# A recurrence's preparation in another order: squares on VectorE, length sums between decay products, three products on GpSimd, a buffer of its own for the turned values

## The edit

Five edits, all in `rwkv_prepare` but for the buffer:

- The squares of kk are two VectorE products (kk, kk) behind the kk products; ScalarE goes from tanh straight to the sigmoids.
- TensorE issues one length sum behind each low-rank product from the ninth on, and the other eight behind the last; 5 warming matmuls behind the fourth product in place of 14, none in place of 8, 2 in place of 6.
- The turned values go to a new buffer `rw_vt`; `r_read` and ScalarE's wait for it are gone.
- GpSimd, behind its eight instructions, makes k-hat times k (2048 columns, `kh_made`), the two halves of kk times exponential (each behind its exponential and its spread lengths, `normed`), and the two halves of r times exponential. VectorE waits for `kh_made` before r times k-hat, then makes the spread products, kk times a, and the remaining halves.
- The r-k sums and the bonus use bank 4 and wait for the first spread product instead of the first gate.

```diff
--- before.py
+++ after.py
@@ -2192,11 +2192,12 @@
...
+                    vt = sb("rw_vt", [P, RC, S], on=on2)
...
-                        rwkv_prepare(on3, lora, r, k, v, w_da, w_g, qr, bh, kh, kk, carry, bonus, gate)
+                        rwkv_prepare(on3, lora, r, k, v, vt, w_da, w_g, qr, bh, kh, kk, carry, bonus, gate)
                     with ExitStack() as on3:
-                        rwkv_chunks(on3, flat(v), flat(r), flat(k), gate, bonus, qr, bh, kh, flat(kk), carry)
+                        rwkv_chunks(on3, flat(v), flat(vt), flat(k), gate, bonus, qr, bh, kh, flat(kk), carry)
...
-            v_tok = r[:, :, :].rearrange("p c s -> p (c s)").rearrange("p (n c f) -> p n c f", n=CH, c=RC)
+            v_tok = vt[:, :, :].rearrange("p c s -> p (c s)").rearrange("p (n c f) -> p n c f", n=CH, c=RC)
...
@@ -2248,22 +2250,28 @@
...
+                    sums_left = [(t, c) for t in range(NT) for c in range(RC)]
+
+                    def add_lengths(count):
+                        for t, c in sums_left[:count]:
+                            mm = pe.matmul(ps[:, 4, t * RH + 2 * c:t * RH + 2 * c + 2], tmp[:, c, t * P:(t + 1) * P],
+                                           c_("headsel"), start=True, stop=True)
+                        del sums_left[:count]
+                        return mm
...
                     for j in range(2 * RC):
                         c, which = divmod(j, 2)
-                        if j == 4:
-                            keep_warm(pe, 14)
                         lo = which * LORA
                         if j >= 4:
                             pe.wait_ge(up_out, j - 3)
                         pe.matmul(ps[:, j % 4, 0:S], w_da[lo:lo + LORA, c * P:(c + 1) * P], lora[lo:lo + LORA, 0, :],
                                   start=True, stop=True).then_inc(up, 1)
-                    keep_warm(pe, 8)
-                    pe.wait_ge(squared, 2)
-                    for t in range(NT):
-                        for c in range(RC):
-                            mm = pe.matmul(ps[:, 4, t * RH + 2 * c:t * RH + 2 * c + 2], tmp[:, c, t * P:(t + 1) * P],
-                                           c_("headsel"), start=True, stop=True)
-                    mm.then_inc(lengths, 1)
+                        if j == 3:
+                            keep_warm(pe, 5)
+                        if j >= 8:
+                            pe.wait_ge(squared, 2)
+                            add_lengths(1)
+                    add_lengths(len(sums_left)).then_inc(lengths, 1)
...
-                    keep_warm(pe, 6)
...
-                    pe.wait_ge(gate_out, 1)
+                    pe.wait_ge(normed, 1)
                     for n in range(CH):
                         for c in range(RC):
                             for hp in range(2):
-                                mm = pe.matmul(ps[head(hp), 0, n * RC + c:n * RC + c + 1], k[head(hp), c, tok(n)],
+                                mm = pe.matmul(ps[head(hp), 4, n * RC + c:n * RC + c + 1], k[head(hp), c, tok(n)],
...
-                    for h in range(2):
-                        act.wait_ge(kk_made, h + 1)
-                        act.activation(part(tmp, h), part(kk, h), ACT.Square).then_inc(squared, 1)
                     act.activation(lora[:, 1, :], lora[:, 1, :], ACT.Sigmoid)
...
-                    act.wait_ge(r_read, 1)
...
-                    act.activation(bonus[:, :, :], ps[:, 0, 0:CH * RC].rearrange("p (n c) -> p n c", n=CH), ACT.Copy)
...
+                    for h in range(2):
+                        dve.wait_ge(kk_made, h + 1)
+                        dve.tensor_tensor(part(tmp, h), part(kk, h), part(kk, h), ALU.mult).then_inc(squared, 1)
...
-                    dve.wait_ge(khat, 1)
-                    chain(dve.tensor_tensor(kh[:, :, :], kh[:, :, :], k[:, :, :], ALU.mult))
+                    dve.wait_ge(kh_made, 1)
                     dve.tensor_tensor(k[:, :, :], r[:, :, :], kh[:, :, :], ALU.mult).then_inc(rk_made, 1)
-                    dve.wait_ge(rk_made, 1)
-                    for h in range(2):
-                        dve.wait_ge(exps, 3 * h + 3)
-                        r_ = units(qr, h)[:, :, CT:]
-                        dve.tensor_tensor(part(kh, h), part(kh, h), part(tmp, h), ALU.mult)
-                        last = dve.tensor_tensor(r_, r_, chunks(r, h), ALU.mult)
-                    last.then_inc(r_read, 1)
                     for b in range(4):
                         dve.wait_ge(spread, b + 1)
                         both = kk[:, 2 * b:2 * b + 2, :]
-                        chain(dve.tensor_tensor(both, both, ps[:, 4 + b].rearrange("p (c s) -> p c s", c=2), ALU.mult))
+                        dve.tensor_tensor(both, both, ps[:, 4 + b].rearrange("p (c s) -> p c s", c=2), ALU.mult)\
+                            .then_inc(normed, 1)
+                    dve.wait_ge(normed, 4)
                     chain(dve.tensor_tensor(bh[:, :, :], kk[:, :, :], aa[:, :, :], ALU.mult))
+                    dve.wait_ge(rk_made, 1)
                     for h in range(2):
+                        dve.wait_ge(exps, 3 * h + 1)
+                        dve.tensor_tensor(part(kh, h), part(kh, h), part(tmp, h), ALU.mult)
                         dve.tensor_tensor(part(bh, h), part(bh, h), part(tmp, h), ALU.mult)
-                        q_ = units(qr, h)[:, :, 0:CT]
-                        dve.tensor_tensor(q_, q_, chunks(kk, h), ALU.mult)
...
@@ -2386,6 +2388,17 @@
                         last = pool.tensor_scalar(kh[:, c, :], aa[:, c, :], col("k_a", c), keep[:, c:c + 1],
                                                   ALU.mult, ALU.add)
                     last.then_inc(khat, 1)
+                    pool.wait_ge(khat, 1)
+                    pool.tensor_tensor(kh[:, :, :], kh[:, :, :], k[:, :, :], ALU.mult).then_inc(kh_made, 1)
+                    for h in range(2):
+                        pool.wait_ge(exps, 3 * h + 2)
+                        pool.wait_ge(normed, 2 * (h + 1))
+                        q_ = units(qr, h)[:, :, 0:CT]
+                        pool.tensor_tensor(q_, q_, chunks(kk, h), ALU.mult)
+                    for h in range(2):
+                        pool.wait_ge(exps, 3 * h + 3)
+                        r_ = units(qr, h)[:, :, CT:]
+                        pool.tensor_tensor(r_, r_, chunks(r, h), ALU.mult)
```

More of the change, by code:

```diff
@@ L2217, in rwkv, with rwkv_prepare @@
                 project("up_rwkv", unit["up_rwkv"], None, by_a, pair=pair, turned_in=turned_in)
-        def rwkv_prepare(on, lora, r, k, v, w_da, w_g, qr, bh, kh, kk, carry, bonus, gate):
+        def rwkv_prepare(on, lora, r, k, v, vt, w_da, w_g, qr, bh, kh, kk, carry, bonus, gate):
             dec = sb("rw_dec", [P, RC, S], on=on)
@@ L2232, in rwkv_prepare @@
                                                   "inverted", "spread", "khat", "centred", "exps", "chain_v", "chain_p"))
-            v_turned, v_out, r_read, rk_made, gated, gate_out, weighed = \
-                (sem("rw_" + n) for n in ("v_turned", "v_out", "r_read", "rk_made", "gated", "gate_out", "weighed"))
+            v_turned, v_out, kh_made, rk_made, normed, gated, gate_out, weighed = \
+                (sem("rw_" + n) for n in ("v_turned", "v_out", "kh_made", "rk_made", "normed", "gated", "gate_out",
+                                          "weighed"))
             head = lambda hp: slice(hp * HD, (hp + 1) * HD)
@@ L2273, in _ @@
                         mm.then_inc(v_turned, 1)
-                    keep_warm(pe, 6)
+                    keep_warm(pe, 2, 7)
                     pe.wait_ge(inverted, 1)
@@ L2331, in _ @@
                     act.wait_ge(weighed, 1)
-                    act.activation(bonus[:, :, :], ps[:, 0, 0:CH * RC].rearrange("p (n c) -> p n c", n=CH), ACT.Copy)
+                    act.activation(bonus[:, :, :], ps[:, 4, 0:CH * RC].rearrange("p (n c) -> p n c", n=CH), ACT.Copy)
                 @block.vector
```

## What the kernel has to compute

```python
r, k, v, zw, za, zg = jnp.split(u, RWKV_SPLITS, axis=-1)
w = -jax.nn.softplus(-(w0 + jnp.tanh(zw) @ w_decay)) - 0.5
decay = jnp.exp(-jnp.exp(w.astype(f32)))
a = jax.nn.sigmoid(a0 + za @ w_a)
g = jax.nn.sigmoid(zg) @ w_g
kk = heads(k * k_k)
kk = kk / jnp.maximum(jnp.sqrt(jnp.sum(kk * kk, axis=-1, keepdims=True)), 1e-12)
k = k * (1.0 + (a - 1.0) * k_a)
...
bonus = jnp.sum(r_h * k_h * r_k, axis=-1, keepdims=True) * v_h
```

## Where the time went without the edit

| | |
|---|---|
| median of 3 runs | 1768.52 us (1767.68 to 1768.96) |
| the profiled execution, its own time | 1769.61 us |
| its span, first to last instruction | 1767.7 us, 31041 instructions |
| granted TensorE clock, mean | 0.981 |
| PE / DVE / ACT / POOL busy, share of the span | 93% / 52% / 34% / 2% |
| the stage `rwkv_prepare` | about 762.9 to 800.3 us of the span |

### Its profile

One profiled execution on the slowest core, in us unless ns is written; L12 is line 12 of the kernel. 1 busy time (PEld: TensorE's weight loads), 2 busy tenths in 40 slices (PEclk: granted clock), 3 DMA queues, 4 the chain that ended last, 5 costly groups with the idle time before them and its releaser, 6 DMA issues. The chain is left out here.

```text
span 1767.7 us, 31041 instructions
## 1 busy us (share of the span) xinstructions
PE 1648.1 (93%) x13322; PEld 1181.5 (67%) x13341; DVE 915.2 (52%) x1475; ACT 603.3 (34%) x886; POOL 29.6 (2%) x45
## 2 busy tenths in 40 slices
PE   6999999897899998989889999899979999999996
PEld 4968888765688887968886986477634444444442
DVE  3566555447775555886764975645641121212112
ACT  3335444135654444351014665534331111111111
POOL 2000000000000000020000000000000000000000
PEclk9999999998999999999999999999989999999999
DMA  9435554242365553310002541542699999999994
GB/s 328 143 143 208 190 189 168 80 153 96 141 236 191 191 191 122 123 49 15 4 4 98 189 168 60 203 166 85 251 393 412 427 427 426 426 427 427 427 426 197
DMA packets 102765, 380.00 MB, mean 215 GB/s; under 512 B 10076, under 2 KB 20559, under 8 KB 89451
## 3 DMA queue, kind: packets, MB, share of 16 engines
q1 hardware_dynamic: 102080, 377.91, 55.3%
q0 software_dynamic: 352, 0.15, 0.0%
q10 hardware_dynamic: 203, 0.04, 0.0%
HBM read 376.94 MB, written 1.14 MB: 214 GB/s over the span
## 5 line engine op out<-in xcount | busy, mean ns | idle before, releaser
L3464 PE MATMUL ps<-moe_slots,moe_h 128*64 128x512 f32 x592 | 155.0, 593 | 3.1 <-DMA moe_slots<-in_w_exp_up 3.1
L1593 DVE TENSOR_TENSOR mlp_w_lo<-weight_slots,mlp_w_hi 128x2048 fp32r<-128x2048 f32 x60 | 134.8, 2288 | 40.4 <-ACT mlp_w_hi L1543 40.4
L3551 DVE TENSOR_TENSOR moe_hidT<-moe_silu,ps 128x256 f32<-128x256 f32 x32 | 13.5, 421 | 230.6 <-ACT moe_silu L3505 230.6
L1543 ACT ACTIVATE mlp_w_hi<-weight_slots 128x2048 fp32r<-128x2048 f32 x60 | 111.5, 1908 | 38.8 <-PE ps L139 38.8
L3464 PE MATMUL ps<-weight_slots,moe_h 128*64 128x512 f32 x432 | 119.9, 594 | 2.4 <-DMA weight_slots<-in_w_exp_up 1.9
L3464 PEld LDWEIGHTS ps<-moe_slots,moe_h 128*64 128x64 f32 x592 | 51.2, 137 | 84.8 <-issue 84.8
L137 PE MATMUL ps<-mlp_w_hi,mlp_hid_hi 128*128 128x512 f32 x256 | 100.7, 393 | 1.8 <-DVE mlp_hid_lo L1606 1.8
L139 PE MATMUL ps<-mlp_w_hi,mlp_hid_lo 128*128 128x512 f32 x256 | 99.8, 390 | 0.0
L138 PE MATMUL ps<-mlp_w_lo,mlp_hid_hi 128*128 128x512 f32 x256 | 99.7, 389 | 0.0
L1498 PE MATMUL ps<-mlp_h_far,mlp_w_hi 128*128 128x512 f32 x256 | 91.0, 393 | 0.0
L1498 PE MATMUL ps<-mlp_h_near,mlp_w_hi 128*128 128x512 f32 x256 | 90.7, 397 | 0.0
(11 more groups left out here) (676 smaller groups left out, 4068.0 us busy)
## 6 DMA issues: line engine op xcount, KB each, us to landing
weight_slots<-in_w_in SPq DMA_DIRECT2D x20, 2048.0 KB, 7.8
moe_slots<-in_w_exp_up SPq DMA_DIRECT2D x18, 2048.0 KB, 22.7
moe_slots<-in_w_exp_down SPq DMA_DIRECT2D x18, 2048.0 KB, 26.6
moe_slots<-in_w_exp_gate SPq DMA_DIRECT2D x18, 2048.0 KB, 26.6
weight_slots<-in_w_up SPq DMA_DIRECT2D x16, 2048.0 KB, 8.4
weight_slots<-in_w_down SPq DMA_DIRECT2D x16, 2048.0 KB, 7.8
weight_slots<-in_w_exp_gate SPq DMA_DIRECT2D x13, 2048.0 KB, 22.7
weight_slots<-in_w_exp_up SPq DMA_DIRECT2D x12, 2048.0 KB, 22.8
```

The source lines that it names most:

```text
L1543: act.activation(piece_slot(w_split[0], jj), raw_piece(jj), ACT.Copy).then_inc(w_hi, 1)
L1593: dve.tensor_tensor(piece_slot(w_split[1], jj), raw_piece(jj), piece_slot(w_split[0], jj).bitcast(F32), ALU.subtract).then_inc(w_lo, 1)
L3464: mm = pe.matmul(ps[side(kind), 0, :], h_sel[:, k, :], w[kind][:, k, :], start=(k == 0), stop=(k == KD - 1))
```

## Forecast, written ahead of the run

Two tails bound the stage, VectorE's and TensorE's with the bonus copy; afterwards VectorE and GpSimd taking turns. Stage +1.6 us, low clock 0.4 and up to 0.3, total +2.3 on 1768.5: 1770.8 us, range 1764.0 to 1774.5.

## On the chip

The edit hardly moved the run time (+0.20%).

The changed kernel is slower by 0.2%: median 1772.41 us against 1768.70 of the kernel before, 15 runs each, ratio 1.0020 (95% interval 1.0012 to 1.0028), that is +3.5 us by the ratio (+2.1 to +5.0). The forecast was +2.3 us. The profiled execution took 1773.2 us (span 1771.4) against 1769.6 (1767.7).

The account below looks back on a forecast made before the run.

Parts of the forecast that it names:

- D: The forecast itself: early gains and GpSimd's port cost nearly cancel, +1 to +3.4 us, 1769.5 to 1771.9; chance 0.55.
- C: Rival: port lock with dear GpSimd products, half product from 2.45 us on, 1773.8 at 2.75, dear end 1776.8; chance 0.25.
- the port: VectorE and GpSimd products of two SBUF tensors exclude each other, so times add; GpSimd's five products 13.5 us in all.
- the low clock: TensorE idling before the spread products may run them at half speed, delaying VectorE 0.4 us; next stage up to 0.3 more.
- B: Rival: port lock but cheap GpSimd products, towards 6.5 us in all, -3.8 us, 1764.7 or up to no change; chance 0.10.
- A: Rival: VectorE and GpSimd share the ports without loss, -6.7 us, 1761.8; chance 0.10.
- Part 1: Squares to VectorE, ScalarE freed, sums interleaved: last sigmoid done 1.7 us earlier, last scan 1.2, long copy 2.5.
- the sign: Part 1 is right if the last sigmoid ends near 772.7 and VectorE's last scan near 773.6.
- the sum: Row-by-row account of the stage: VectorE and GpSimd in turn end at 801.9, next matmul 802.2 against 800.62, +1.6 us.
- Part 2: Own buffer for turned values frees ScalarE: TensorE's tail ends by 796.3 instead of 800.33, 4 us earlier, no longer a bound.
- The early 2.5 us: VectorE's long copy of inverted lengths could end at 778.55 instead of 781.05; GpSimd's first product then uses up the gain.

Follow-up runs that it names:

- the probe: Kernel before plus a scratch stage running products on GpSimd and VectorE alone, then together; GpSimd's 2048-column product alone 4.49 us, VectorE's 2.29.
- the pair of runs with the sums last: Changed kernel with all 16 length sums behind the last low-rank product: GpSimd's products kept, stage 39.58 us, ratio 1.0008; all products on VectorE, 36.11 us, 0.9982.
- the fastest kernel: Changed kernel with sums last, one half product on GpSimd, others on VectorE, spread products ahead of the values' transposes: stage 34.21 us, ratio 0.9966.

## Looking back

### Why the prediction was right, and where not

**The frame held.** +2.3 us forecast, +3.5 measured, inside the range and on the right side; forecast D (+1 to +3.4) and C (over that) share the interval. The median (1772.41) lies 0.5 us over D's upper end (1771.9). D's mechanism at the port is the one that was shown; its size came from elsewhere than I thought. That the number is near is in part luck. I had the stage at 39.3 us on the measure used here, 39.7 with the low clock; it took 42.84, 3.1 us more, and some 1.4 us of its 5.1 came back in later work, which I had at nothing or a small loss.

**The port: right.** GpSimd's prices were 4.5 and 2.25, measured 4.53 and 2.37 in the kernel, 4.49 and 2.34 alone. The half product was guessed rather than known: the 0.56 us of 256 columns were taken four times for want of a row. The 4497 ns that the prediction names from the Trainium skill (GPSIMD Engine Reference, section Performance versus the Vector engine) stand there for an addition; for the product the probe agrees (4.49 us). Two-tensor products exclude each other, products with an input in PSUM do not. C's premise (a half product over 2.45 us), B's (under 1.5) and A's (ports free of each other) fell. From GpSimd's first half product (790.03) to VectorE's end (805.54) are 15.5 us; four times 2.37 plus 2.29 and four times 1.14 are 16.3, less the 1.2 in which VectorE still read PSUM: 15.1. What the five products cost together is 3.5 us of stage by the pair of runs with the sums last.

**Part 1: the step that failed.** I gave each low-rank product with its sum 0.28 + 0.23 = 0.51 us. It took 0.94. Each of the two numbers came from a row in which one kind of matmul follows its like the earlier trace rows, and alternating they cost 0.43 us more (ScalarE did not hold them back: from 770.68 to 773.97 it waited 0.46 to 0.47 us for each of these products). With eight of them the last sigmoid is 3.4 us later than I had it, and the clock made it 5: 14.7 us after the first product to its end, against the 9.8 I had and 11.5 before. The last scan ended at 776.74, where I had named 773.6 as the sign. So part 1's 1.7 us of gain turned into 3.2 of loss. With the sums last it did end at 9.5, and the stage took 39.58 us, close to the 39.7 of the sum. The price of the interleaving, with the low clock it ran into, is 42.84 - 39.58 = 3.3 us of stage.

**The low clock: the right worry in the wrong place.** I allowed 0 to 1.0 us for a fall in an idle stretch ahead of the spread products. TensorE fell while it was busy without a gap, in the alternation, and for 10 us. At the next stage's start I had "up to 0.3 more": the way from its first matmul to that of the inversion (824.49 before, 830.80 after) is 23.9 us before and 25.0 after, 1.1 more, as the low clock now covers its first 5.7 us. On the other side I had not foreseen that the work behind it would give 2.7 us back (+6.3 us at the inversion's start, +3.65 at the recurrence's end). I had taken it as given that a shift in this stage reaches the end in full; it did not.

**Part 2: right.** No bound any more; TensorE's tail ended at 798.17, 7.4 us ahead of VectorE. I had it at 796.3: the spread products ended at 790.5 in place of 786.3, and the gates took 3.65 us where I had allowed 5.33.

**The early 2.5 us.** I had the roots of the lengths there before the subtraction ended. They came 1.6 us after it (781.33 against 779.76), and the long copy ended at 786.50, 23.5 us after the first product, against 18.1 before. Of this the GpSimd product is 3.3 us, by which it held the 32-column instruction ahead of the copy, as the sum had it happen to one of VectorE's next operations.

**The account.** Squares, buffer, fewer warmings and VectorE's order together -1.6 us of stage (36.11 against 37.70), GpSimd's products +3.5, sums between products +3.3. These are the steps of one way from before to after, so that they make up the measured 5.1 says nothing for them. They are not independent parts either: with the sums in between, moving the products made nothing in two traces (43.12 against 42.84), but with a fall of the clock at another moment, and the products alone on the kernel before made 5.0 (42.86 against 37.86), the low clock in the transposes included. A slip in reading the rows bears on nothing: VectorE has fifteen products behind the long copy before, not fourteen.

### What to carry to other kernels

In these runs work moved from VectorE to GpSimd shortened VectorE's list only beside instructions with an input in PSUM; beside products of two SBUF tensors, and beside one-input instructions too, the two lists had to be added, and GpSimd's part counted double (4.5 against 2.3 us for 2048 columns). A small matmul put between others is to be priced from a row in which the two kinds alternate, not from rows of each kind by itself. Where an engine's tail is shortened, look first which other tail ends at the same moment: the buffer alone brought nothing. That the later gain needed it is argued and not run: in the fastest kernel TensorE's tail is the last as it is.

### What the hardware showed that I had not expected

- A VectorE instruction of one input and 32 columns is held like a large one: 3.49 us in place of 0.18 while GpSimd's product ran.
- Between two engines that both have work ready, the port changed hands after each product, strictly in turn (3.3 us a pair, three times over).
- TensorE's granted clock fell to 1.2 GHz during gapless work of small matmuls, 11 us after the stage's first product in six traces with different work at that moment, 8.5 and 8.6 in two, 15 in three and not before 28 in three. The cause is not settled.
- Two traces of one kernel begin this stage within 0.5 us of each other in the span, different kernels with the same instructions ahead of it up to 4 us apart. With it goes a stretch of lower clock near 340 us, which seven traces have and seven have not. A comparison of single executions by their whole time has this in it; whether the medians have, is not shown.
